# Modulation rows on the matrix engine, unit low parts on VectorE, four key buffers, another order of the first loads

**Profile.** One profiled execution on the slowest core, in us unless ns is written; L12 is line 12 of the kernel. 1 busy time (PEld: TensorE's weight loads), 2 busy tenths in 40 slices (PEclk: granted clock), 3 DMA queues, 4 the chain that ended last, 5 costly groups with the idle time before them and its releaser, 6 DMA issues.

```text
span 523.3 us, 7596 instructions; the slowest of 8 cores (512.4 to 523.3 us)
## 1 busy us (share of the span) xinstructions
PE 456.0 (87%) x2626; PEld 382.7 (73%) x2630; DVE 351.5 (67%) x672; ACT 253.7 (48%) x481; POOL 179.3 (34%) x190
## 2 busy tenths in 40 slices
PE   2257898999999899999978999999979999999980
PEld 0145797999898889899756777777757676787760
DVE  1999866747777677773596645555667888755646
ACT  2224551515050505241554666565577989873523
POOL 3143431011111111221154844766513432357353
PEclk9996998999999999999999999999998999999996
DMA  7998468495759485543642553787997889734912
GB/s 216 327 321 258 125 166 227 125 249 131 202 144 245 130 257 156 155 122 104 189 153 95 176 187 120 196 239 252 271 254 237 262 269 262 264 106 138 270 50 80
DMA packets 54032, 101.12 MB, mean 193 GB/s; under 512 B 5781, under 2 KB 37973, under 8 KB 50134
## 3 DMA queue, kind: packets, MB, share of 16 engines
q1 hardware_dynamic: 53994, 100.63, 64.5%
HBM read 76.35 MB, written 24.26 MB: 192 GB/s over the span
## 4 chain that ended last, share of the span: by engine, by line
PE 36%; DVE 17%; issue 14%; DMA 13%; ACT 7%; SPq 7%; POOL 5%; ACTq 0%; POOLq 0%; DVEq 0%
PE ps L876 8%; PE ps L878 7%; PE ps L877 7%; DMA k_lo_rows<-k_lo 7%; SPq L653 6%; DMA raw<-in_w_units 4%; DVE ada_w L1509 3%; PE ps L1122 3%; DVE h_own L1486 2%; PE ps L1143 2%; DMA xt<-in_x_t 2%; ACT p L1391 2%; PE ps L903 2%; POOL wd_lo L578 2%; ACT wd_hi L1210 2%
## 5 line engine op out<-in xcount | busy, mean ns | idle before, releaser
L578 POOL TENSOR_TENSOR wd_lo<-raw,wd_hi 128x512 fp32r<-128x512 f32 (+1 forms) x44 | 72.7, 1652 | 73.9 <-ACT wd_hi L1210 72.9
L903 PE MATMUL ps<-h_ring,wk_hi 128*128 128x512 f32 x224 | 80.8, 402 | 2.2 <-DVE k_sum L1494 2.2
L807 POOL TENSOR_TENSOR k_lo<-k_sum,k_hi 128x256 fp32r<-128x256 f32 x32 | 23.3, 736 | 151.9 <-ACT k_hi L1245 151.9
L876 PE MATMUL ps<-wv_hi,h_ring 128*128 128x264 f32 (+1 forms) x224 | 64.3, 287 | 2.7 <-DVE v_st L1504 2.7
L1210 ACT ACTIVATE wd_hi<-raw 128x1024 fp32r<-128x1024 f32 x44 | 46.3, 1057 | 40.6 <-PE ps L878 29.6
L578 DVE TENSOR_TENSOR wd_lo<-raw,wd_hi 128x512 fp32r<-128x512 f32 x42 | 31.1, 744 | 48.6 <-ACT wd_hi L1210 48.2
L1245 ACT ACTIVATE k_hi<-k_sum 128x256 fp32r<-128x256 f32 x32 | 13.4, 418 | 104.0 <-DMA k_lo_rows<-k_lo 64.6
L904 PE MATMUL ps<-h_ring,wk_lo 128*128 128x256 f32 x224 | 63.5, 283 | 0.0
L877 PE MATMUL ps<-wv_lo,h_ring 128*128 128x264 f32 (+1 forms) x224 | 63.4, 283 | 0.0
L878 PE MATMUL ps<-wv_hi,h_ring 128*128 128x264 f32 (+1 forms) x224 | 63.3, 283 | 0.0
L876 PE MATMUL ps<-wd_hi,h_own 128*128 128x512 f32 (+1 forms) x144 | 57.7, 401 | 4.6 <-DVE wd_lo L578 4.3
(11 more groups left out here) (246 smaller groups left out, 1094.7 us busy)
## 6 DMA issues: line engine op xcount, KB each, us to landing
raw<-in_w_units SPq DMA_DIRECT2D x62, 512.0 KB, 4.8
ada_w<-in_ada_t SPq DMA_DIRECT2D x8, 1025.0 KB, 13.3
xt<-in_x_t SPq DMA_DIRECT2D x8, 1024.0 KB, 9.7
k_hi_twice<-k_hi SPq DMA_DIRECT2D x128, 64.0 KB, 2.5
v_parts<-v_st SPq DMA_DIRECT2D x16, 512.0 KB, 4.3
kA<-k_hi_twice SPq DMA_DIRECT2D x8, 1024.0 KB
v<-v_parts SPq DMA_DIRECT2D x8, 1024.0 KB, 7.5
k_lo_rows<-k_lo SPq DMA_DIRECT2D x32, 128.0 KB, 2.7
```

The lines of the kernel that those rows point to most:

```text
L578: engine.tensor_tensor(lo[:, cols], raw_of(u)[:, cols], f32(hi[:, cols]), ALU.subtract).then_inc(done, 1)
L807: gp.tensor_tensor(k_lo[:, idx % 2, :], k_sum[:, idx % 2, :], f32(k_hi[:, idx % 2, :]), ALU.subtract).then_inc(k_lo_ready, 1)
L876: nc.tensor.matmul(o, hi, w_hi, start=begin, stop=False)
L903: nc.tensor.matmul(o, wk_hi[:, k, cols], h[:, k, :], start=(k == 0), stop=False)
```

**Timings so far.**

| what | value |
|---|---|
| time, median of 3 runs | 528.42 us |
| time of the profiled execution | 525.11 us |
| its span, slowest core (all cores) | 523.3 us (512.4 to 523.3) |
| busy over the span: TensorE, VectorE, ScalarE, GpSimd | 87%, 67%, 48%, 34% |
| TensorE busy, 0 to 50 us | 21.6 us |
| TensorE busy, 50 to 260 us | 201.1 us |
| VectorE busy, 10 to 50 us | 35.6 us |
| DMA share of 10:20, 20:30, 30:40, 40:50 us | 0.97, 0.99, 0.96, 0.79 |
| x of the first tile: issued, landed | 1.68 us, 11.89 us |

**Task.**

```python
ada = c @ w_ada[l] + b_ada[l]
shift, scale, gate = jnp.split(ada, 3, axis=-1)
h = rms_norm(x, g_norm[l]) * (1.0 + scale[:, None, :]) + shift[:, None, :]
proj = h @ w_in[l]
...
merged = jax.nn.sigmoid(ga) * y_a + jax.nn.sigmoid(gb) * y_b
x = x + gate[:, None, :] * (merged @ w_out[l])
...
return rms_norm(x, g_final)
```

**Patch.** The scale and shift rows are computed on TensorE: for each channel group, 2 x 8 products of a 128x128 float32 piece of the transposed weight with one column of `c` are summed in PSUM, and VectorE adds the bias. The low parts of the key and value units are all formed on VectorE (they were on GpSimd for the four key units and the first value unit). The rounded key buffers are four instead of two. x of the first tile is loaded ahead of the modulation weights, the first key unit follows the first of those, the value units and the second x come ahead of the small constants, and the third x comes ahead of the first key stores. The token sums of the first tile are summed over the channel groups by TensorE instead of a reduction on VectorE. The rest of the diff, not shown, sizes buffers and waits to match.

```diff
@@ -57,6 +57,7 @@
 PAIRS = [(0, 8), (1, 9), (2, 3), (4, 5), (6, 7), (10, 11), (12, 13), (14, 15)]
 NP = len(PAIRS)
+K_RING = 4
 A_SLOTS = 8
 PT_ = 2 * P
...
@@ -285,8 +286,8 @@
     raw_units = [u for u in range(UNITS) if u not in LATE_WV]
     raw_no = {u: n for n, u in enumerate(raw_units)}
-    vector_lo = [u for u in split_units if u in WV[1:] or u >= U_TILE]
-    pool_lo = [u for u in split_units if u not in WV[1:]]
+    vector_lo = [u for u in split_units if u in WK or u in WV or u >= U_TILE]
+    pool_lo = [u for u in split_units if u not in WK and u not in WV]
     vector_lo_no, pool_lo_no = ({u: n for n, u in enumerate(part)} for part in (vector_lo, pool_lo))
     tile_bank = [TILE0, V_BANK, TILE0, V_BANK, TILE0, V_BANK, TILE0, TILE0]
@@ -639,20 +644,20 @@
-                    sp.dma_start(ada_w[:, a % 4], I["ada_t"][a].rearrange("t p k -> p t k")).then_inc(ada_loaded[a % 4], 16)
+                    sp.dma_start(ada_w[:, a % 4], I["ada_t"][a].rearrange("p (t k c) -> p t k c", t=2, k=KT)).then_inc(ada_loaded[a % 4], 16)
-                    hi, lo = (f32(x[:, idx % 2, :]).rearrange("r (s t) -> r s t", t=P) for x in (k_hi, k_lo))
+                    hi, lo = (f32(x[:, idx % K_RING, :]).rearrange("r (s t) -> r s t", t=P) for x in (k_hi, k_lo))
-                            sp.dma_start(dst, hi[e * HD:(e + 1) * HD]).then_inc(k_stored[idx % 2], 16)
+                            sp.dma_start(dst, hi[e * HD:(e + 1) * HD]).then_inc(k_stored[idx % K_RING], 16)
-                    sp.dma_start(dst, lo).then_inc(k_stored[idx % 2], 16)
+                    sp.dma_start(dst, lo).then_inc(k_stored[idx % K_RING], 16)

@@ -661,30 +666,37 @@
                     sp.dma_start(vd[:, :, s, :].rearrange("h p c -> p h c"), f32(v_st[:, q % 2]).rearrange("p a (e b) c -> p (a e) (b c)", e=2)).then_inc(v_stored[q % 2], 16)
                 sp.dma_start(c_row[0:1, 0:D], I["c"]).then_inc(c_loaded, 16)
+                load_x(0)
+                for dst, name in ((g_col, "g_col"), (c_col, "c_col"), (scale_bias, "scale_bias")):
+                    sp.dma_start(dst[:], I[name]).then_inc(g_loaded, 16)
                 load_ada(0)
-                load_x(0)
-                sp.dma_start(g_col[:], I["g_col"]).then_inc(g_loaded, 16)
+                load_unit(WK[0])
+
+                def load_spread(dst, name, loaded):
+                    sp.dma_start(dst[:], I[name].to_broadcast(list(dst.shape))).then_inc(loaded, 16)
+
+                spread_loads = ((bf_row, "b_f", bf_loaded), (sink, "sinks", small), (inv_freq, "inv_freq", small))
+
                 for a in range(1, KT):
+                    if a % 2 == 0:
+                        load_unit(WK[a // 2])
                     load_ada(a)
-                    if a % 2:
-                        load_unit(WK[a // 2])
+                    if a in (3, 4, 5):
+                        load_spread(*spread_loads[a - 3])
+                for u in WV:
+                    load_unit(u)
+                load_x(1)
                 for dst, name in ((ada_bias, "ada_bias"), (no_pred, "no_pred"), (earlier, "earlier"), (pos_i, "pos")):
                     sp.dma_start(dst[:], I[name]).then_inc(small, 16)
-                for dst, name in ((sink, "sinks"), (bf_row, "b_f"), (inv_freq, "inv_freq")):
-                    sp.dma_start(dst[:], I[name].to_broadcast(list(dst.shape))).then_inc(small, 16)
                 sp.dma_start(key_mask[:], I["key_mask"].rearrange("s (n p) -> (s n) p", p=P)).then_inc(mask_loaded, 16)
-                load_unit(WV[0])
-                load_unit(WV[1])
-                load_unit(WV[2])
-                load_unit(WV[3])
-                load_x(1)
                 for u in WA:
                     load_unit(u)
+                load_x(2)
                 store_k(0, 0)
                 store_k(0, 1)
                 nxt = WG[0]
                 for n in range(NP):
-                    if n + 2 < NP:
+                    if n and n + 2 < NP:
                         load_x(n + 2)
                     for ct in range(0 if n else 2, K_TILES):
                         store_k(n, ct)
...
@@ -789,22 +800,21 @@
                 const(gp.tensor_copy(ident_b[:], ident[:]))
                 assert made[0] == EARLY_CONSTS, made[0]
-                for u in (*WK, WV[0]):
-                    lo_unit(gp, nc.gpsimd, unit_lo, u)
-                gp.wait_ge(small, SMALL)
-
-                const(gp.tensor_scalar(win_mask[:, 0:P], win_mask[:, 0:P], no_pred[:, 0:1], 0.0, ALU.add, ALU.add))
-                assert made[0] == CONSTS, made[0]
                 for idx in range(FIRST_K):
                     if idx in (1, 2):
                         lo_unit(gp, nc.gpsimd, unit_lo, WA[idx - 1])
+                    if idx == 2 * K_TILES:
+                        gp.wait_ge(small, SMALL)
+
+                        const(gp.tensor_scalar(win_mask[:, 0:P], win_mask[:, 0:P], no_pred[:, 0:1], 0.0, ALU.add, ALU.add))
+                        assert made[0] == CONSTS, made[0]
                     if idx == 7 * K_TILES:
                         for u in range(U_TILE, U_TILE + WD):
                             lo_unit(gp, nc.gpsimd, unit_lo, u, 1)
                     gp.wait_ge(k_hi_ready, idx + 1)
-                    if idx >= 2:
-                        gp.wait_ge(k_stored[idx % 2], K_STORES * (idx // 2))
-                    gp.tensor_tensor(k_lo[:, idx % 2, :], k_sum[:, idx % 2, :], f32(k_hi[:, idx % 2, :]), ALU.subtract).then_inc(k_lo_ready, 1)
+                    if idx >= K_RING:
+                        gp.wait_ge(k_stored[idx % K_RING], K_STORES * (idx // K_RING))
+                    gp.tensor_tensor(k_lo[:, idx % K_RING, :], k_sum[:, idx % 2, :], f32(k_hi[:, idx % K_RING, :]), ALU.subtract).then_inc(k_lo_ready, 1)
                 for step, *what in order:
                     if step == "split":
                         lo_unit(gp, nc.gpsimd, unit_lo, what[0], 1)
@@ -878,18 +888,32 @@
                     return nc.tensor.matmul(o, lo, w_hi, start=False, stop=end)
                 def token_sums(n):
-                    pe.wait_ge(acc_done, n + 2)
-
-                    if n == 1:
-                        pe.wait_ge(own_y_ready, KT)
-                    elif n:
-                        pe.wait_ge(y_ready, n - 1)
-                    for b in range(2):
-                        parts = len(tile_halves(n))
-                        for i in range(parts):
-                            last = nc.tensor.matmul(ps[:, STAT, PT_ + b:PT_ + b + 1], acc[:, i, b * P:(b + 1) * P], ones[:, 0:1],
-                                                    start=(i == 0), stop=(i == parts - 1))
+                    if n == 0:
+
+                        for k in range(KT):
+                            pe.wait_ge(sq_done, 1 if k < KT // 2 else 2)
+                            for b in range(2):
+                                last = nc.tensor.matmul(ps[:, STAT, PT_ + b:PT_ + b + 1], squares[:, k, b * P:(b + 1) * P], ones[:, 0:1],
+                                                        start=(k == 0 and b == 0), stop=(k == KT - 1 and b == 1))
+                    else:
+                        pe.wait_ge(acc_done, n)
+
+                        if n == 1:
+                            pe.wait_ge(own_y_ready, KT)
+                        else:
+                            pe.wait_ge(y_ready, n - 1)
+                        for b in range(2):
+                            last = nc.tensor.matmul(ps[:, STAT, PT_ + b:PT_ + b + 1], acc[:, b * P:(b + 1) * P], ones[:, 0:1], start=True, stop=True)
                     last.then_inc(stat_done, 1)
+
+                def modulation(a):
+
+                    pe.wait_ge(ada_loaded[a % 4], 16 * (a // 4 + 1))
+                    for t in range(2):
+                        col = 2 * a + t
+                        for k in range(KT):
+                            last = nc.tensor.matmul(ps[:, ADA_BANK[a % 2], col:col + 1], ada_w[:, a % 4, t, k, :], c_col[:, k:k + 1], start=(k == 0), stop=(k == KT - 1))
+                        last.then_inc(ada_used, 1)
                 def spread(n):
                     pe.wait_ge(rstd_ready, n + 1)
@@ -906,6 +930,8 @@
                 def own_keys():
                     for k in range(KT):
+                        if k + 1 < KT:
+                            modulation(k + 1)
                         pe.wait_ge(h_lo, k + 1)
                         if k % 2 == 0:
                             wait_lo(pe, WK[k // 2])
@@ -961,6 +987,8 @@
                     nc.tensor.matmul(ps[:, C_BANK + half, :], ones[0:1, :], c_row[0:1, half * CH:(half + 1) * CH], start=True, stop=True).then_inc(c_spread, 1)
                 pe.wait_ge(consts, EARLY_CONSTS)
                 token_sums(0)
+                pe.wait_ge(g_loaded, 3 * 16)
+                modulation(0)
                 spread(0)
                 for n in range(NP):
@@ -968,10 +996,10 @@
                         own_keys()
                         values(0, 0, 0)
                         values(0, 0, 1)
```

(109 more changed lines are left out.)

**Outcome.** Run time went up by 5.5%.

The changed kernel takes 556.69 us (median of 4 runs, 555.02 to 558.98) against 528.13 us of the kernel before beside it. The ratio is 1.055, with a 95% interval of 1.050 to 1.061: slower by 28.6 us. In some executions one die runs at a lower clock and the time is longer (563.45 us in one of the kernel before); the ratios leave such executions out, and the last experiment, of whose six executions five were such, has no ratio.

What follows compares the result with a forecast made beforehand. The prediction took TensorE to replace VectorE as the first tile's bound at the same length. At the full rate it summed 528.4 + 2 - 3, about 527 us, and predicted 528 us, range 517 to 553.

Steps and rivals of the forecast that it cites:

- level at 0.52: Whole kernel: time within 2% of the kernel before, chance 0.52; faster by over 2% 0.13, slower 0.35.
- What bounds the kernel where the change acts: First tile: VectorE sets the order before, TensorE is the bound after; what counts is when the last key product starts.
- The cost of a record: Small products on TensorE: about 0.21 us a record at the slow rate, 0.11 to 0.12 at the full one.
- the full rate after a slow start: First tile: TensorE comes up to the full rate and is through at about 55 us; kernel about 527 us.
- the other branch: First tile: TensorE at the slow rate throughout, through at about 88 us.
- The end of the tile: First tile, full rate: its end adds 2 us to the kernel's 528.4 us.
- Token sums: First tile on TensorE: 32 records of token sums take 3.5 to 7 us.
- Key products in issue: First tile on TensorE: key products, 18.5 and 11.8 us in overlapping durations, take some 11 to 20 us in issue.
- First sums: Start of the first tile: with x loaded first, the first token sums come at 7.5 us.
- The four key buffers and the rest: Behind the first tile: four key buffers take away waits for stores, worth 2 to 4 us.
- The strongest way to the other side: First tile: small products do not bring the clock up, tile ends some 30 us later, kernel about 556 us; slower 0.35.
- the rival's own price: Whole kernel, if small products do not bring the clock up: about 556 us; chance of slower 0.35.

Runs made afterwards that it cites:

- the last experiment: Three dense 128x512 products ahead of the token sums, and 64 equal columns in sum and modulation products, against the changed kernel: 530.57 us median.

**Why the prediction was wrong.**

The prediction said 528 us, within 517 to 553, and level at 0.52; it came out at 556.69, slower.

**The main cause, stated outright.** The 128 modulation products, 256 records on TensorE, took 47.5 us of the first tile on the slowest core, because six of their eight groups ran with TensorE's clock at 1.2 GHz (0.21 us a record) while the engine was busy without a gap. The key products between them and the token sums ahead of them ran at the slow rate as well. With the products back on VectorE and all else as changed, the kernel took 523.62 us, against 526.88 of the kernel before; so they cost about 33 us. About 21 of those came back when each product moved 64 equal columns instead of one and nothing else was altered (534.98 us, ratio 1.016): the clock, once up, then stayed up. With three dense products (512 columns) ahead and 64 columns in the token sums as well, every group of the tile ran at the rate of 2.4 GHz: from the first sum to the first value product it was 44.5 us, against 76.2 in the changed kernel. That kernel was about level with the one before (medians 530.57 and 530.75 us, fastest executions 529.09 and 526.25).

**What bounds the kernel where the change acts: right.** VectorE set the first tile before, and the end of this tile is what counts: it moved by 30.4 us (54.6 to 85.0 us) and the kernel by 28.6.

**The cost of a record: right at both rates.** 0.21 and 0.11 to 0.12 us were read from the token sums, and both occur in the modulation groups: 6.62 / 32 = 0.207, and 3.63 / 32 = 0.113.

**The step that failed: which rate.** The prediction took "the full rate after a slow start" as the likeliest case and had TensorE through at about 55 us. It gave no row in which the clock had come up under one-column products; that it would come up was assumed. Measured was the other branch, 85 us where 88 was worked out. One column per product did not keep the clock: with three dense products ahead of it, the clock came up, fell again at about 14 us while the one-column token sums ran (0.97 granted in 13 to 14 us, 0.50 in 14 to 15), and the kernel took 557.55 us. In the changed kernel it came up twice behind the dense key products between the groups, near 51 and 58.4 us, and was down again at 55 and 61.8, each time at about the end of the one-column group. The full-rate branch itself was well sized: with the clock up throughout the groups, the first value product stood at 56.2 us, though the sums began only at 11.75.

By the Trainium skill ("TensorE: Matmul & The Clock Gate", section "What's actually happening") the gate goes "based on how busy the PE has been recently". Taken as the busy time of the profile, that would have given the full-rate branch; the measurement decides, and here 10.00 of 10 us busy went with 1.2 GHz.

**The other terms.** The end of the tile: the sum had it cost 2 us, though its own 55 us is 0.4 behind the 54.65 us at which the last key product started before; measured were 30.4. Token sums: 3.5 to 7 us said, 6.96 measured. Key products in issue: 11 to 20 us said, about 21 measured (8.84 to 85.03 us less 6.96, 47.5 and 0.5 for sums, modulation and the spread of the token scales). First sums at 7.5 us said, 8.84 measured. The four key buffers and the rest: 2 to 4 us said, 3.3 us measured for all the rest of the change together, with the modulation back on VectorE. Where it comes from is only partly known: the waits for stores are gone from ScalarE, TensorE was busy 1.9 us more of 85 to 240 us, and the first value product came about 1.7 us earlier in the median of the eight cores, 0.1 us on the slowest. The four buffers were not run alone.

**The strongest way to the other side was the one that came**: the tile some 30 us later and about 556 us. The trace gave no reason to put it second. It held no stretch in which one-column products ran long enough to show what the clock does, and the range stopped 3 us short of the rival's own price.

**What to carry to other kernels.**

Work moved to TensorE has two prices, one for each clock, and a full busy column does not say which holds: put the products' moving columns beside it, and look in the trace for a long stretch of such products before you choose. Where a matrix-vector product must go there, moving 64 equal columns instead of one cost next to nothing here (a group of 32 records took 3.52 us at the full rate against 3.63 with one column, and 6.72 at the slow rate against 6.62), and the clock held under it; in these runs it came up only with dense products or right behind them. And when the first limit of a stretch is lifted, look at the next one: with the modulation back on VectorE and no unit's low part on GpSimd beside it, the waits for loads grew from 8.3 to 18.9 us, and the tile of the slowest core ended at 54.5 us, as before.

**What the runs showed of the hardware.**

- TensorE, busy without a gap on products of one column, ran at the rate of 1.2 GHz from 8.84 to 29.77 us in the changed kernel (0.21 us a record). With dense products ahead the clock was up when the sums began, and fell at about 14 us during the one-column sums, without any idle time; from 20 to 50 us it was then granted 0.50 with TensorE busy 10.00 of every 10 us, three bursts of key products among them.
- With products of 64 columns in sums and modulation, and TensorE busy without a gap from 8.5 us on, the clock stayed at 1.2 GHz to 41.6 us on the slowest core, where it rose at the end of the second eight dense key products; from there to the end of the tile it held. On the other seven cores it rose during the first eight or behind them. Other widths were not run.
- The granted clock read 1.00 up to the first change that the trace recorded: in the kernel after it says 1.00 for 40 to 50 us and 0.50 for 70 to 80 us, for the same 44 instructions in each.
- A low part of h (128x256) took VectorE 2.1 to 2.6 us while GpSimd formed a unit's low part beside it in the kernel before, and 0.48 us otherwise.
